# Transposing the FFN's hidden tile on TensorE through PSUM instead of by DMA in 16-bit planes

## The edit

The way through the planes is taken out. `turn_h` becomes a `transpose4` on TensorE: for block b - 1 it stands between the two `in_block`s of block b, and for the last block between the two `wide`s of the first output chunk. It waits until `h` of both token tiles has been written. `h_high` casts from the PSUM bank and `h_low` subtracts against it, both one block behind instead of two. `hidden` waits for the transposes instead of for `split_h`. `split_h`, `h_merge`, the DMA transpose, four semaphores and three tiles go. The second product waits for the turns' `tr_taken` instead of `hT_lo_ready`.

```diff
@@ TensorE
+            def turn_h(l, f, b):
+                for t in range(T):
+                    wait_acc_taken(pe, l, f * FFN2 + b, t)
+                transpose4(("h", l, f, b),
+                           [h[:, t, c * P:(c + 1) * P] for c in (0, 1) for t in range(T)])
+
                 for b in range(1, FB):
                     in_block(l, g0 + b, 0)
+                    turn_h(l, f, b - 1)
                     in_block(l, g0 + b, 1)
...
-                    pe.wait_ge(hT_lo_ready, (2 * l + f) * FB + ks[-1] // 2 + 1)
+                    if i:
+                        wait_tr_taken(pe, ("h", l, f, ks[-1] // 2))
+                        wait_tr_taken(pe, ("h", l, f, ks[-1] // 2 - 1))
+                    else:
+                        wait_tr_taken(pe, ("h", l, f, 1))
+                        wait_tr_taken(pe, ("h", l, f, 0))
...
                     wide(l, g, g0 + FB, 0, hT, ks, i == 0, i == final)
+                    if i == 0:
+                        turn_h(l, f, FB - 1)
                     wide(l, g, g0 + FB, 1, hT, ks, i == 0, i == final, mid)
@@ SyncE
-            def turn_h(l, f, b):
-                at = (2 * l + f) * FB + b
-                sp.wait_ge(h_split, T * (at + 1))
-                sp.wait_ge(h_whole, at)
-                sp.dma_start_transpose(hT_planes[:].rearrange("p a (g n) -> p (a g) n", n=P),
-                                       h_planes[:].rearrange("p a k t n -> p (a k t n)")
-                                       ).then_inc(h_turned, 16)
@@ ScalarE
-            def split_h(l, f, b, t):
-                ...
-                nc.scalar.copy(h_planes[:, :, :, t, :],
-                               h[:, t, :].bitcast(U16).rearrange("p (k n a) -> p a k n", k=2, a=2)
-                               ).then_inc(h_split, 1)
             def h_high(l, f, b):
-                act.wait_ge(h_whole, (2 * l + f) * FB + b + 1)
-                nc.scalar.copy(hT_hi[:, 2 * b:2 * b + 2, :], hT_whole[:]).then_inc(hT_hi_ready, 1)
+                wait_tr_full(act, ("h", l, f, b))
+                nc.scalar.copy(hT_hi[:, 2 * b:2 * b + 2, :],
+                               bank(("h", l, f, b)).rearrange("p (k n) -> p k n", k=2)
+                               ).then_inc(hT_hi_ready, 1)
...
-                        split_h(l, f, b - 1, 0)
-                        split_h(l, f, b - 1, 1)
                     silu(l, f, b, 0)
-                    if b > 1:
-                        h_high(l, f, b - 2)
+                    if b:
+                        h_high(l, f, b - 1)
                     cast(hf + 1)
...
-                        split_h(l, f, FB - 1, 0)
-                        split_h(l, f, FB - 1, 1)
-                    if i < 2:
-                        h_high(l, f, FB - 2 + i)
+                        h_high(l, f, FB - 1)
@@ VectorE
-            def h_merge(l, f, b):
-                ...
             def h_low(l, f, b):
+                name = ("h", l, f, b)
                 dve.wait_ge(hT_hi_ready, (2 * l + f) * FB + b + 1)
-                nc.vector.tensor_tensor(hT_lo[:, 2 * b:2 * b + 2, :], hT_whole[:],
+                nc.vector.tensor_tensor(hT_lo[:, 2 * b:2 * b + 2, :],
+                                        bank(name).rearrange("p (k n) -> p k n", k=2),
                                         hT_hi[:, 2 * b:2 * b + 2, :].bitcast(F32),
-                                        ALU.subtract).then_inc(hT_lo_ready, 1)
+                                        ALU.subtract).then_inc(tr_taken[TURN[name] % 2], 1)
             def hidden(l, f, b, t):
                 if b:
-                    dve.wait_ge(h_split, T * ((2 * l + f) * FB + b - 1) + t + 1)
+                    wait_tr_full(dve, ("h", l, f, b - 1))
...
-                    if b > 1:
-                        h_merge(l, f, b - 2)
                     sub(hf - 1)
                     sub(hf)
                     hidden(l, f, b, 0)
-                    if b > 1:
-                        h_low(l, f, b - 2)
+                    if b:
+                        h_low(l, f, b - 1)
```

More of the change, by code:

```diff
@@ L13 @@
 U8 = mybir.dt.uint8
-U16 = mybir.dt.uint16
 P = 128
@@ L165, in trunk @@
         h = place("h", [P, T, 256])
[L168 to L172, removed]
         ffn_end, end[0] = end[0], arena_at
@@ L218, in trunk @@
         hT_hi_ready = sem("hT_hi_ready")
[L219 to L222, removed]
         silu_ready = sem("silu_ready")
@@ L611, in _ @@
                              ).then_inc(raw_landed[hf % RAWS], 16)
[L613 to L616, removed]
             for t in range(T):
@@ L676, in square @@
                                      accum_out=meansq[:, t:t + 1]).then_inc(meansq_ready, 1)
-            def split_h(l, f, b, t):
-                at = (2 * l + f) * FB + b
-                wait_acc_taken(act, l, f * FFN2 + b, t)
-                act.wait_ge(h_turned, 16 * at)
-                nc.scalar.copy(h_planes[:, :, :, t, :],
-                               h[:, t, :].bitcast(U16).rearrange("p (k n a) -> p a k n", k=2, a=2)
-                               ).then_inc(h_split, 1)
             def h_high(l, f, b):
-                act.wait_ge(h_whole, (2 * l + f) * FB + b + 1)
-                nc.scalar.copy(hT_hi[:, 2 * b:2 * b + 2, :], hT_whole[:]).then_inc(hT_hi_ready, 1)
+                wait_tr_full(act, ("h", l, f, b))
+                nc.scalar.copy(hT_hi[:, 2 * b:2 * b + 2, :],
+                               bank(("h", l, f, b)).rearrange("p (k n) -> p k n", k=2)
+                               ).then_inc(hT_hi_ready, 1)
             def silu(l, f, b, t):
@@ L1073, in ffn @@
                         hidden(l, f, FB - 1, 1)
-                    if i < 2:
-                        h_merge(l, f, FB - 2 + i)
                     sub(hf - 1)
                     sub(hf)
-                    if i < 2:
-                        h_low(l, f, FB - 2 + i)
+                    if i == 0:
+                        h_low(l, f, FB - 1)
                     if i == 2 and l == 0 and f == 0:
```

## The computation

```python
def swiglu_ffn(x, w_in, w_out):
    gate, up = jnp.split(x @ w_in, 2, axis=-1)      # 1024 -> 2 x 2816
    return (jax.nn.silu(gate) * up) @ w_out         # 2816 -> 1024

for l in range(DEPTH):                              # 2
    x = x + 0.5 * swiglu_ffn(rmsnorm(x, norm_ffn1[l]), w_ffn1_in[l], w_ffn1_out[l])
    ...                                             # the mixer: retention, pooling, convolution
    x = x + 0.5 * swiglu_ffn(rmsnorm(x, norm_ffn2[l]), w_ffn2_in[l], w_ffn2_out[l])
return rmsnorm(x, norm_final)
```

## The kernel as it stood

| | |
|---|---|
| median of 3 runs | 1157.63 us (1157.31 to 1157.77) |
| time of the profiled execution | 1157.31 us |
| its span, first to last instruction | 1155.5 us |
| TensorE busy | 1144.0 us, 99% |
| VectorE, ScalarE busy | 779.9 us (67%), 586.8 us (51%) |
| mean granted clock of TensorE | 0.999 |
| DMA engines busy, mean moved | 56.4% of 16 engines on SP's queue, 200 GB/s |

### Its profile

One profiled execution on the slowest core, in us unless ns is written; L12 is line 12 of the kernel. 1 busy time (PEld: TensorE's weight loads), 2 busy tenths in 40 slices (PEclk: granted clock), 3 DMA queues, 4 the chain that ended last, 5 costly groups with the idle time before them and its releaser, 6 DMA issues.

```text
span 1155.5 us, 13277 instructions
## 1 busy us (share of the span) xinstructions
PE 1144.0 (99%) x5198; PEld 945.4 (82%) x5198; DVE 779.9 (67%) x953; ACT 586.8 (51%) x687; POOL 41.9 (4%) x67
## 2 busy tenths in 40 slices
PE   9999999999999999999999999999999999999997
PEld 6888888888888888888888888888888888888886
DVE  6656465699997766555465656367989976665643
ACT  7655535443535565645365554354435456555442
POOL 2000001000100010000010000020001001000000
PEclk9999999999999999999999999999999999999999
DMA  9966664542654556656576756455436645766540
GB/s 369 321 196 215 185 234 170 213 173 100 225 213 158 203 199 215 236 165 234 184 261 195 227 191 235 174 201 187 150 119 237 233 149 183 227 238 205 176 182 37
DMA packets 80271, 231.56 MB, mean 200 GB/s; under 512 B 50241, under 2 KB 50625, under 8 KB 55377
## 3 DMA queue, kind: packets, MB, share of 16 engines
q1 hardware_dynamic: 77712, 223.63, 56.4%
q0 software_dynamic: 1648, 6.06, 1.6%
q10 hardware_dynamic: 848, 1.02, 0.3%
HBM read 218.11 MB, written 1.05 MB: 190 GB/s over the span
## 4 chain that ended last, share of the span: by engine, by line
PE 97%; DVE 2%; ACT 1%; DMA 0%; issue 0%; POOLq 0%; ACTq 0%; POOL 0%; DVEq 0%
PE acc L332 31%; PE acc L334 31%; PE acc L333 31%; PE tr L392 2%; DVE w_lo L969 0%; ACT w_hi L642 0%; DVE qk L1227 0%; DMA ident_gain<-in_ident 0%; PE tr L470 0%; PE tr L480 0%; DVE sideT_lo L1280 0%; DVE xT_lo L1005 0%; DVE ua L1218 0%; ACT v L804 0%; DVE w_lo L979 0%
## 5 line engine op out<-in xcount | busy, mean ns | idle before, releaser
L642 ACT CAST w_hi<-raw 128x2048 fp32r<-128x2048 f32 (+1 forms) x206 | 379.4, 1851 | 278.0 <-PE acc L334 274.8
L969 DVE TENSOR_TENSOR w_lo<-raw,w_hi 128x2048 fp32r<-128x2048 f32 (+1 forms) x206 | 448.2, 2211 | 94.3 <-ACT w_hi L642 94.2
L332 PE MATMUL acc<-w_hi,xT_hi 128*128 128x512 f32 x1184 | 467.0, 394 | 1.2 <-DVE w_lo L979 1.2
L334 PE MATMUL acc<-w_hi,xT_lo 128*128 128x512 f32 x1184 | 461.5, 390 | 0.0
L333 PE MATMUL acc<-w_lo,xT_hi 128*128 128x512 f32 x1184 | 460.9, 389 | 0.0
L334 PEld LDWEIGHTS acc<-w_hi,xT_lo 128*128 128x128 f32 x1184 | 222.2, 188 | 47.0
L332 PEld LDWEIGHTS acc<-w_hi,xT_hi 128*128 128x128 f32 x1184 | 222.4, 188 | 45.8 <-issue 1.1
L333 PEld LDWEIGHTS acc<-w_lo,xT_hi 128*128 128x128 f32 x1184 | 222.6, 188 | 44.3
L1032 DVE SCALAR_TENSOR_TENSOR h<-acc,rs,silu_gate 128x256 f32<-128x256 f32 x88 | 42.5, 483 | 175.0 <-ACT silu_gate L698 175.0
L332 PE MATMUL acc<-w_hi,hT_hi 128*128 128x512 f32 x352 | 137.5, 391 | 0.0
L334 PE MATMUL acc<-w_hi,hT_lo 128*128 128x512 f32 x352 | 137.0, 389 | 0.0
(11 more groups left out here) (117 smaller groups left out, 557.7 us busy)
## 6 DMA issues: line engine op xcount, KB each, us to landing
raw<-in_weights SPq DMA_DIRECT2D x194, 1024.0 KB, 4.8
raw<-in_weights SPq DMA_DIRECT2D x10, 512.0 KB, 3.6
bias<-in_gate_bias POOLq DMA_DIRECT2D x6, 512.0 KB, 7.5
raw<-in_weights SPq DMA_DIRECT2D x8, 256.0 KB, 3.5
scale_row<-in_pool_scale POOLq DMA_DIRECT2D x2, 512.0 KB, 8.6
x<-in_x SPq DMA_DIRECT2D x3, 256.0 KB, 7.6
band<-in_band POOLq DMA_DIRECT2D x1, 768.0 KB, 6.3
hT_planes<-h_planes SPq DMA_TRANSPOSE x44, 3.0
```

The source lines that it names most:

```text
L332: nc.tensor.matmul(o, a_hi, b_hi, start=first, stop=False)
L334: return nc.tensor.matmul(o, a_lo, b_hi, start=False, stop=last)
L642: nc.scalar.copy(w_hi[:, hf % HIGHS, 0:n], raw[:, hf % RAWS, 0:n]).then_inc(hi_split, 1)
L969: nc.vector.tensor_tensor(w_lo[:, hf % RAWS, 0:n], raw[:, hf % RAWS, 0:n], w_hi[:, hf % HIGHS, 0:n].bitcast(F32), ALU.subtract).then_inc(l ...
```

## Timing with the edit

Slower: a run takes 1.9% more time than it did.

| | before | after |
|---|---|---|
| median | 1157.47 us (1157.2 to 1157.77, 4 runs) | 1179.12 us (1179.02 to 1179.2, 4 runs) |
| span of the profiled execution | 1155.5 us | 1177.4 us |

The ratio is 1.0188, with a 95% interval of 1.0176 to 1.0201: slower by 21.65 us. The forecast was 1179.0.

A forecast was written before the change was run, and what follows sets the result against it. TensorE, busy 1144.0 of 1155.5 us, was taken as the bound. Profiled 1157.31 + 20.9 for turns + 0.65 for one wait - 0 for other edits = 1178.9; the median, 0.3 higher, 1179.2; taken 1179.0, range 1176.7 to 1182.0.

The forecast's parts named there:

- What bounds the kernel: Whole kernel: TensorE, busy 1144.0 of 1155.5 us; work put on it is paid in full, work removed elsewhere returns almost nothing.
- The price of a turn: FFNs: each of 44 new groups of four transposes on TensorE costs 0.475 us, 20.9 us in all.
- What a turn is made of: TensorE: 0.35 us from first transpose to next product, starts about 0.09 apart; the rest mainly a first product at 0.32, not 0.227.
- The shown duration as a price: Rival, FFN turns: 176 transposes paid at the shown 271 ns each, 47.7 us, giving 1205.7 us; chance 0.02.
- The late `h`: First FFN's first block: late norm factor makes TensorE wait for `h` at the very first turn, 0.65 us, once.
- The slack of the other 43 turns: Common FFN blocks: `h` is written before its turn is due, with 4.1 and 4.3 us to spare where read.
- The other edits at nothing: ACT and DVE: removing `split_h` (50.2 us) and `h_merge` (33.3 us), hidden under TensorE, and changing operand reads gain nothing.
- A price for each turn's waits: Rival, every new turn: its three waits cost 0.06 us more, 2.6 us in all, giving 1181.6; chance 0.10 including related cases.
- A fall of the clock: Rival, FFNs: turns lower the clock to 1.2 GHz for one in ten matmuls, 72 us more, 1251; chance 0.02.
- A shorter step: Rival, FFN matmuls: less SBUF traffic cuts TensorE's step from 0.2266 to 0.2198 us, giving 1157.3, not slower; chance 0.03.
- A partly hidden turn: Rival, FFN turns: each costs only 0.35 us, with no slower product behind, giving 1173.4 us; chance 0.03.

The follow-up runs named there:

- The doubled turn: Kernel after, with each of the 44 turns issuing its four transposes twice, into the same places: 1198.04 us.
- the pieces: Kernel after, with the turns of blocks 0 to 9 of each FFN cut into two halves (1179.44 us) or four single transposes (1180.61 us).

## Review

### Why the prediction was right, point by point

- **What bounds the kernel.** Right: the work goes to the engine without room. The two kernels that issue the same matmuls and turns as the kernel before, one without the plane work and one with its copies and merges doubled, took the time of the kernel before.
- **The price of a turn.** 0.475 was forecast, 0.483 measured from stage to stage: 44 times that is 21.25 us for 20.9. The price came from differences of starts in the kernel before, in the mixer above all, and it carries over to the FFNs.
- **What a turn is made of.** Wrong: the working said that transposes start about 0.09 us apart, and that the rest is a slower product behind them. The doubled turn showed 0.11 apart, and the pieces about 0.02 for an interruption. For four transposes both splits give the same sum, so this mistake cost nothing here; it cost 3.5 us in the forecast for eight, and the split made from that run cost the two forecasts on pieces 1.5 and 5.1 us.
- **The shown duration as a price.** Rejected with reason: 176 transposes are shown with 272 ns each and cost 0.12 us. The Trainium skill ("TensorE: Matmul & The Clock Gate", section "Part 4: PE-mode transpose") has about 275 ns for one in a kernel, beside its figure for bf16; the shown duration of these float32 ones agrees, the price is less than half.
- **The late `h`.** Right in place and cause, 0.70 for 0.65. The slack of the other 43 turns was right too: no other wait on `h` is listed. At the first block of the second FFN, where 4.3 us to spare were forecast, `h` is written by 417.07 + 0.48 = 417.55 and the turn stands at 421.74, 4.2 us later (timelines of DVE and TensorE in the kernel after):

```profile
417.07 0.48 DVE L1001 SCALAR_TENSOR_TENSOR h<-acc,rs,silu_gate 128x256 f32<-128x256 f32 x1 [0.99 <-ACT silu_gate L680]
421.74 0.60 PE L380 MATMUL tr<-ident_gain,h 128*128 128x128 f32 x4
```

- **The other edits at nothing.** Right, and shown from both sides. The busy times that were forecast for them were off: ACT 540.7 for 536, DVE 754.0 for 746. Groups of instructions overlap, and the page counts a moment in which two are busy once. All groups of ACT together fell by 51.3 us (614.9 to 563.6), its busy time by 46.1; those of DVE by 34.0 (808.5 to 774.5), its busy time by 25.9. So some of what was taken out had lain over its neighbours.
- **The rivals.** A price for each turn's waits, 0.06 on top of 0.475: none, since a turn with its waits costs 0.483 in the FFNs, where 0.48 was read in the kernel before; the price of the late `h` came once and not in each FFN. A turn that is moved takes its waits along, so that the 186.72 us a stage at either place speak of the place alone. A fall of the clock: it stayed at 0.999, and in the kernel with eight transposes a turn it was 1.00. A shorter step: the stage without turns has 181.41 us, as before. A partly hidden turn: even a single transpose amid products is paid.
- **The time.** The profiled execution's 1157.31 + 21.25 + 0.70 is 1179.26; it took 1179.24. The forecast's sum of 1178.9 for it was 0.35 short in the turns and 0.05 in the wait. That the forecast of 1179.0 lies only 0.1 from the median of 1179.12 is partly luck: 0.1 was added because the median of the kernel before lay 0.3 above its profiled execution, and that of the kernel after lay 0.1 below its own.

### What to carry to other kernels

Where one engine is busy throughout and waits for none of it, work that is moved onto it is paid whole and work that is taken off the others returns nothing. Price a short matmul from differences of starts over a stretch with a known count, never from its shown duration, and divide by gaps, not by instructions. And look at every wait of the full engine, the small ones too: one line moved in the order of VectorE was worth 2.6 us, while 83 us of work on the others were worth none.

### What the runs showed of the hardware

Float32 transposes of 128x128 in a row start 0.107 to 0.11 us apart, half of the 0.2266 us of an fp32r matmul with 512 columns, though they stream a quarter of its columns; one alone amid such matmuls costs 0.13. A DMA transpose of the two planes of one block landed in 3.0 us (median of 44) in the kernel before, among weight loads, without any trace in TensorE's step: the stage is 181.41 us with the DMA transposes and without them. The idle time shown ahead of a matmul that waited is short of what was lost, 0.52 for 0.71 and 1.07 for 1.28 us.
